# Memory projections by token half within each weight slot, with a signal for each bank

**Profile.** The page is one execution under the profiler, slowest core; times in us unless marked ns, Lnnn a source line. Parts: engine busy times, 40 slices in busy tenths (PEclk is TensorE's granted clock), DMA queues, the critical chain, the costliest instruction groups (busy, mean ns, idle before and its releaser), DMA issues.

```text
span 406.7 us, 10818 instructions; the slowest of 8 cores (404.4 to 406.7 us)
## 1 busy us (share of the span) xinstructions
PE 381.5 (94%) x4578; PEld 281.0 (69%) x4578; DVE 211.2 (52%) x538; ACT 176.7 (43%) x362; POOL 131.9 (32%) x152
## 2 busy tenths in 40 slices
PE   2999999989988999998899989999999999999995
PEld 2677786768864567766688777676766777677673
DVE  0487889874878328657375222212321665575201
ACT  4655579698662752485815444062113110111021
POOL 2265497894421340019555966100000000000000
PEclk9999999999989899999999999999999999999998
DMA  7997713124003232369443999799999999999301
GB/s 221 300 330 222 220 52 103 53 64 143 2 2 90 74 121 90 106 187 317 170 156 84 294 330 333 232 334 315 336 346 330 312 330 341 339 321 315 116 3 39
DMA packets 23995, 82.08 MB, mean 202 GB/s; under 512 B 3270, under 2 KB 4326, under 8 KB 23820
## 3 DMA queue, kind: packets, MB, share of 16 engines
q1 hardware_dynamic: 22950, 78.56, 60.5%
q0 software_dynamic: 784, 2.82, 1.9%
q10 hardware_dynamic: 214, 0.03, 0.0%
HBM read 78.50 MB, written 2.89 MB: 200 GB/s over the span
## 4 chain that ended last, share of the span: by engine, by line
PE 74%; DVE 11%; POOL 6%; ACT 3%; issue 3%; DMA 3%; ACTq 0%; SPq 0%; DVEq 0%; POOLq 0%
PE pg L833 58%; PE pm L833 11%; POOL t_WL L2233 2%; DMA t_more_raw<-in_weights_dram 2%; PE pg L945 2%; POOL t_lev L2244 1%; DMA t_kvT<-in_x_dram 1%; DVE t_XL L1308 1%; PE pm L1131 1%; DVE pg L1356 1%; ACT t_tmp L1821 1%; PE pm L1055 1%; DVE t_past L1295 1%; DVE t_past L1297 1%; POOL t_lev L2289 1%
## 5 line engine op out<-in xcount | busy, mean ns | idle before, releaser
L2233 POOL TENSOR_TENSOR t_WL<-t_raw,t_WH 128x512 fp32r<-128x512 f32 (+1 forms) x30 | 55.3, 1860 | 41.2 <-ACT t_WH L1821 40.9
L833 PE MATMUL pg<-t_more_raw,t_xw 128*32 128x128 f32 (+1 forms) x1056 | 62.2, 311 | 0.0
L833 PEld LDWEIGHTS pg<-t_more_raw,t_xw 128*32 128x32 f32 (+1 forms) x1056 | 42.4, 119 | 15.8 <-issue 5.2
L833 PE MATMUL pg<-t_XH,t_WH 128*128 128x512 f32 (+1 forms) x120 | 49.8, 415 | 2.4 <-POOL t_WL L2233 1.4
L833 PE MATMUL pg<-t_WH,t_XH 128*128 128x512 f32 x128 | 45.1, 412 | 3.8 <-DVE t_Kn L1325 1.9
L833 PE MATMUL pg<-t_XL,t_WH 128*128 128x512 f32 (+1 forms) x120 | 47.1, 392 | 0.0
L833 PE MATMUL pg<-t_XH,t_WL 128*128 128x512 f32 x112 | 43.9, 392 | 0.0
L2394 POOL TENSOR_TENSOR t_yrow<-t_x_pk,t_w_final 128x384 f32<-128x384 f32 x1 | 1.0, 998 | 130.6 <-ACT t_yrow L1821 130.6
L1821 ACT ACT_TABLE_LOAD x27 | 34.6, 1283 | 1.7 <-PEq L2521 1.3
L833 PEld LDWEIGHTS pg<-t_WH,t_XH 128*128 128x128 f32 x128 | 24.1, 188 | 10.7 <-issue 4.8
L833 PE MATMUL pg<-t_raw,t_XO 128*80 128x512 f32 (+1 forms) x64 | 29.3, 558 | 0.0
(11 more groups left out here) (328 smaller groups left out, 685.3 us busy)
## 6 DMA issues: line engine op xcount, KB each, us to landing
t_more_raw<-in_weights_dram SPq DMA_DIRECT2D x86, 512.0 KB, 15.6
t_raw<-in_weights_dram SPq DMA_DIRECT2D x48, 512.0 KB, 5.3
t_kvT<-in_x_dram SPq DMA_DIRECT2D x4, 512.0 KB, 6.8
t_tmp<-in_mem_prompt_dram SPq DMA_DIRECT2D x1, 1024.0 KB, 11.8
t_memT<-in_mem_cols_dram SPq DMA_DIRECT2D x1, 1024.0 KB, 14.9
t_Kn<-in_cache_mem_k_dram SPq DMA_DIRECT2D x1, 1024.0 KB, 7.9
t_Vn<-in_cache_mem_v_dram SPq DMA_DIRECT2D x1, 1024.0 KB, 8.4
out_dram<-t_Kn POOLq DMA_DIRECT2D x1, 1024.0 KB, 11.5
```

Of the source, the lines that this page charges most:

```text
L833: return pe.matmul(out, lhsT, rhs, start=start, stop=stop, skip_group_check=within)
L2233: q = pool.tensor_tensor(low_of(n)[:, m], buffer(n)[:, m], high_of(n)[:, m].bitcast(F32), ALU.subtract)
```

**Timings so far.**

| what | value |
|---|---|
| time, median of 3 runs | 410.37 us (409.91 to 410.67) |
| span of the profiled execution, slowest core | 406.7 us (cores: 404.4 to 406.7) |
| TensorE matmul busy | 381.5 us, 94% of the span |
| VectorE, ScalarE, GpSimd busy | 52%, 43%, 32% |
| granted TensorE clock, by core | 0.989 to 1.000 |
| memory projections on TensorE | 186.96 to 254.1 us |
| one part (six matmuls) in the chain of waits | 1.39 us |

**Computes.**

```python
def memory_kv(mem, norm_mem, w_k, w_v):
    bsz = mem.shape[0]
    mn = rmsnorm(mem, norm_mem)
    k = (mn @ w_k).reshape(bsz, -1, MEM_HEADS, MEM_HEAD_DIM)
    v = (mn @ w_v).reshape(bsz, -1, MEM_HEADS, MEM_HEAD_DIM)
    return k, v
...
    q = l2norm(q) * (DK_A ** -0.5)
```

**Change tried.** Each part of a slot now covers one token half: part 0 does both 128-row blocks of the slot for bank 0, part 1 both blocks for bank 1. The last matmul of bank 0 in a group raises a signal of its own, on which VectorE starts `evac0`; `evac1` waits for the end of the slot as before. The first group waits for each bank by itself: bank 0 for the rows of z, bank 1 for those of c_g. `("l2", 4)` stands two list entries later, behind one more part of w_k.

```diff
-    fill += turned("z")[1][1:] + turned("c_g")[1][1:] + wk[4:6] + [("l2", 4)] + wk[6:17] + [("l2q",)] + wk[17:] + [("post", G_OF[("w_k", 0)])]
+    fill += turned("z")[1][1:] + turned("c_g")[1][1:] + wk[4:8] + [("l2", 4)] + wk[8:17] + [("l2q",)] + wk[17:] + [("post", G_OF[("w_k", 0)])]
...
+        half_pe = Steps(sem("half_pe"), [(g, ["t0"]) for g in range(len(OUTS)) if OUTS[g][0] in ("w_k", "w_v")])
...
-                    if PREV[g] is not None and not (kind in ("w_k", "w_v") and g > G_WK):
+                    if PREV[g] is not None and kind not in ("w_k", "w_v"):
...
-                    for t in range(2):
-                        if begins and g > G_WK:
-
+                    t = k
+                    if n == FIRST_SLOT[g]:
+                        if g > G_WK:
                             pe.wait_ge(*post_dve.at(PREV[g], f"evac{t}"))
-                        mh, ml = (m[:, kk, t * P:(t + 1) * P] for m in (MH, ML))
-                        mm(bank(t), mh, wh, begins, False)
+                        else:
+                            pe.wait_ge(*rows_act.at(G_OF[(("z", "c_g")[t], 0)], "rows"))
+                    for j in range(2):
+                        first, last = n == FIRST_SLOT[g] and j == 0, n == LAST_SLOT[g] and j == 1
+                        at = 2 * (n - FIRST_SLOT[g]) + j
+                        wh, wl = (by_k(w, kind)[:, j, :] for w in (high_of(n), low_of(n)))
+                        mh, ml = (m[:, at, t * P:(t + 1) * P] for m in (MH, ML))
+                        mm(bank(t), mh, wh, first, False)
                         mm(bank(t), mh, wl, False, False)
-                        q = mm(bank(t), ml, wh, False, ends)
+                        q = mm(bank(t), ml, wh, False, last)
+                    if n == LAST_SLOT[g] and t == 0:
+                        q.then_inc(*half_pe.did(g, "t0"))
...
-                if kind not in CONV:
+                if kind not in CONV + ("w_k", "w_v"):
                     v.wait_ge(slot_done, LAST_SLOT[g] + 1)
...
                     for t in range(2):
+                        v.wait_ge(*((slot_done, LAST_SLOT[g] + 1) if t else half_pe.at(g, "t0")))
                         v.scalar_tensor_tensor(to[:, t, m], bank(t), mstat[:, 4 + t:5 + t], to[:, t, m], ALU.mult, ALU.add)\
                             .then_inc(*post_dve.did(g, f"evac{t}"))
```

**Outcome.** The kernel needs nearly the same time, 0.31% less.

The changed kernel takes 409.19 us, the kernel before 410.62 us (medians of 16 runs each). One run of each was slow (447.13 us after, 459.51 us before), and the ratio leaves these two out: 0.9969, with an interval of 0.9958 to 0.9980. That is about 1.3 us less, where 2.9 us were forecast.

A forecast was written before the change was run, and what follows sets the result against it. TensorE was taken to bound the memory projections, with only its waits to win: 1.4 + 0.3 + 0.4 + 0 + 0.8 = 2.9 us, so 410.4 - 2.9 = 407.5 us, range 405.6 to 409.3.

The forecast's parts named there:

- TensorE bounds the stage, and its few waits are what can be won: Memory projections, roughly 187 to 254 us: TensorE is hardly ever idle; reordering can win only its waits for other engines.
- The waits ahead of the first projection (for the rows of c_g) and ahead of the fourth sum of squares (for c_g) go: Start of the memory projections: waits of 0.5 and 1.0 us should go, together 1.4 to 1.5 us.
- At the first K evacuation: First bank change: most of the 0.94 us wait stays unless VectorE's queue moves up; 0 to 0.9 us won, say 0.3.
- At the second K evacuation: VectorE had been idle for only 0.36 us before it, which is what the change wins; counted as 0.4 us.
- At the first V evacuation: VectorE wasn't idle at all before it, so the longest wait, 1.5 us, stays; gain 0.
- At the last V evacuation: VectorE had been idle for 5.61 us before it, so the whole 0.8 us wait goes.
- The gain is let through to the end: Late stage shows no TensorE wait for weights, so the whole 2.9 us reaches the end of the kernel.
- The slower end: Later sum of squares delays its VectorE product, first evacuation and the recurrence's last chunk: about 411.5 us; chance of slower 0.04.

**Why the prediction was off in size.**

The prediction had the way right and the size wrong: 2.9 us forecast, 1.3 us measured. That 409.19 us still lies in its range of 405.6 to 409.3 us is due to the width of the range. **The main cause** is that TensorE, once its own waits were taken away, ran into the work of other engines, which stayed where it was. With a table load and the two activations of the norm of q taken out of ScalarE's queue, in both kernels, which brings VectorE's evacuation and the next weights earlier alike, the change was worth 3.04 us instead of 1.42.

These two numbers are of "the stage", the time from the transposition of z, just ahead of the memory projections, to the first matmul of w_out behind them: 70.85 us before and 69.43 us after on core 3, which reaches it at almost the same time in both executions (183.20 and 183.15 us). The projections come in four groups, w_k 0 and 1 and w_v 0 and 1. Each group fills two banks, which VectorE has to evacuate; a bank change is the start of the next group in the same banks, and between the groups' matmuls stand the steps of two recurrences. The next group also needs its weights split in a high part, by ScalarE, and a low part, by GpSimd. At the first bank change that low part was ready at 201.14 us after the change and at 201.19 us before (core 3), and TensorE, which ended its first projection 1.4 us sooner, waited 1.21 us for it.

Point by point, on core 3:

- *TensorE bounds the stage, and its few waits are what can be won.* Half of it held: its waits in the stage summed to 5.92 us before and to 4.13 us after, but part of what went came back under other names.
- *The waits ahead of the first projection (for the rows of c_g) and ahead of the fourth sum of squares (for c_g) go, 1.4 to 1.5 us.* 1.72 us of waits went and 0.36 us for a GpSimd product came: TensorE ended the first projection 1.36 us ahead, close to the forecast. But with the sum of squares put back alone the wait of 1.35 us returned and the stage grew by only 0.06 us: this term and the next were no independent ones.
- *At the first K evacuation 0 to 0.9 us, say 0.3, because TensorE comes earlier too and VectorE must have moved up.* This step failed. The wait went from 0.94 to 1.21 us: 0.27 us lost instead of 0.3 won. The caution about VectorE was right: its queue did not move, and by its evacuation alone, an estimate from when that ended (200.68 us), some 0.84 us of wait would have stayed. But VectorE's queue wasn't the last condition, the split of the next weights on GpSimd was. The step asked only when the named engine came free, not what else the matmul needs.
- *At the second K evacuation 0.4 us.* The wait went from 0.94 to 0.46 us: right.
- *At the first V evacuation nothing, since VectorE wasn't idle.* 1.48 us before and after: right.
- *At the last V evacuation 0.8 us.* The whole 0.84 us went: right.
- *The gain is let through to the end.* This step failed between the bank changes, and it cost the most. It asked only whether the late stage waits for weights, and there nothing was lost (151.95 us before and 151.82 us after from w_out to the end). But the two recurrences between the groups' matmuls took back 0.56 and 0.39 us. With two subtractions of VectorE changed into fills that read nothing, 0.36 us of the stage came back; with the store of K moved to the end of GpSimd's queue, 0.44 us. What held up the remaining 0.2 us of the first loss stays open.
- *The slower end*, a later product for the norm of q, did not come: ScalarE and VectorE did that work at the same time as before (the product on VectorE started at 198.97 us before and 198.96 us after).

In sum: 2.9 less 0.57 at the first bank change and 0.95 between bank changes is 1.38 us; the stage measured 1.42 us, and the ratio of the runs stands for 0.8 to 1.7 us.

**What to carry to other kernels.**

A wait in a profile names the condition that was met last; before adding up waits to be removed, look up when each other condition of the same instruction was met. Here the split was ready at 201.19 us against a start at 202.34 us, so up to that start no more than 1.15 us could be won while the split stayed in its place; the prediction had 1.7 us up to there, and 1.09 us came. Of several waits in a row on one engine, only as much can go as the slowest chain on the other engines leaves, so count them as one term with that chain as its bound. And work of other engines interleaved behind the change follows only if it was fed by the engine that got faster: its queues, and what they collide with, have to be looked through up to the end of the stage.

**What the hardware showed that was not expected.**

- A subtraction on VectorE of 128x128 with both inputs in SBUF took 0.28 to 0.31 us when GpSimd had no work and 1.34 to 1.44 us when it began near the start of one of GpSimd's splits (about 1.26 us each). Those that began later in a split took 0.39 to 0.87 us, and all of them ended about 0.1 us behind the end of a split (core 3, before and after). The evacuations, which read one input from PSUM, took 1.40 us for two beside a split (core 2, at 201.87 us after) and 1.41 us where no split ran (core 2, at 254.11 us before), and a fill took 0.17 us beside the splits. The Trainium skill, SBUF — State Buffer, section "Who interferes with whom", says that a VectorE instruction with two SBUF inputs contends with a GpSimd instruction that reads SBUF, and that one with at most one such input, outside the 2-port modes, does not. The trace agrees with that rule. The consequence here is that VectorE's work can get longer just by starting earlier: the first of the two subtractions behind w_k 1 went from 0.39 to 1.44 us by a start 1.1 us earlier.
- ScalarE loaded a table of 1.28 us ahead of the logarithm and another ahead of the exponential that follows it, so that 1.23 us of activations held its queue for 3.8 us (193.43 to 197.26 us). The Trainium skill, ScalarE: Activation LUTs, section "What ACT_TABLE_LOAD costs", has about 1283 ns for the load itself: the trace agrees.
